# Eight extra stream slots in a hybrid decoder layer: four opened after the scores and four after the values, instead of eight after the values

**Profile.** How to read it: one execution, slowest core, us unless ns; L and a number is a source line. 1 busy time by engine, 2 the same in 40 slices (tenths; PEclk the granted TensorE clock), 3 DMA queues, 4 the chain that set the end, 5 groups by cost and what they waited for, 6 DMA issues and landing times.

```text
span 340.9 us, 4995 instructions; the slowest of 8 cores (336.1 to 340.9 us)
## 1 busy us (share of the span) xinstructions
PE 316.1 (93%) x1780; PEld 236.8 (69%) x1780; DVE 236.6 (69%) x448; ACT 205.9 (60%) x363; POOL 31.1 (9%) x69
## 2 busy tenths in 40 slices
PE   0699997999999999999999989999999999999880
PEld 0367477799888689999995765996456556765540
DVE  0637656473678735567669968877398899749984
ACT  1772355544664434445547794675699998858842
POOL 3006900010010200502000000000000000000000
PEclk9999999999999999999999999999999999999997
DMA  7999483330744290322399999999999999999911
GB/s 151 314 320 312 137 250 118 123 125 0 246 115 133 87 279 11 121 63 62 88 292 304 343 327 339 330 307 301 320 313 333 337 333 314 326 330 328 339 50 31
DMA packets 21221, 76.31 MB, mean 224 GB/s; under 512 B 2379, under 2 KB 2507, under 8 KB 21197
## 3 DMA queue, kind: packets, MB, share of 16 engines
q1 hardware_dynamic: 21117, 75.73, 69.9%
q0 software_dynamic: 80, 0.26, 0.3%
HBM read 75.72 MB, written 0.26 MB: 223 GB/s over the span
## 4 chain that ended last, share of the span: by engine, by line
PE 58%; DMA 24%; ACT 7%; DVE 5%; issue 3%; SPq 1%; ACTq 0%; DVEq 0%
PE bank L1432 15%; PE bank L1434 14%; PE bank L1433 14%; DMA raw<-stream 14%; DMA more<-stream 10%; PE bank L1465 6%; ACT w_h L500 4%; DVE w_l L506 2%; PE bank L1476 2%; PE bank L1724 2%; PE bank L1725 1%; PE bank L1535 1%; PE bank L1536 1%; PE bank L1793 1%; SPq L573 1%
## 5 line engine op out<-in xcount | busy, mean ns | idle before, releaser
L506 DVE TENSOR_TENSOR w_l<-raw,w_h 128x1024 fp32r<-128x1024 f32 x56 | 68.0, 1232 | 21.7 <-ACT w_h L500 21.5
L500 ACT ACTIVATE w_h<-raw 128x1024 fp32r<-128x1024 f32 x56 | 58.3, 1054 | 11.4 <-DMA raw<-stream 7.8
L506 DVE TENSOR_TENSOR w_l<-more,w_h 128x1024 fp32r<-128x1024 f32 x40 | 47.7, 1217 | 9.1 <-ACT w_h L500 8.9
L500 ACT ACTIVATE w_h<-more 128x1024 fp32r<-128x1024 f32 x40 | 41.0, 1050 | 7.7 <-DMA more<-stream 7.2
L1432 PE MATMUL bank<-w_h,x_l 128*128 128x256 f32 x128 | 37.0, 289 | 1.8 <-DVE k_s L1066 1.8
L1434 PE MATMUL bank<-w_h,x_h 128*128 128x256 f32 x128 | 36.1, 282 | 0.0
L1433 PE MATMUL bank<-w_l,x_h 128*128 128x256 f32 x128 | 36.0, 281 | 0.0
L1432 PE MATMUL bank<-w_h,a_l 128*66 128x512 f32 x72 | 33.4, 463 | 1.5 <-DVE a_l L1250 1.3
L1433 PE MATMUL bank<-w_l,a_h 128*66 128x512 f32 x72 | 28.3, 393 | 0.0
L1434 PE MATMUL bank<-w_h,a_h 128*66 128x512 f32 x72 | 28.3, 392 | 0.0
L1432 PE MATMUL bank<-x_h,w_l 128*128 128x512 f32 x64 | 26.4, 412 | 0.0
(11 more groups left out here) (231 smaller groups left out, 725.9 us busy)
## 6 DMA issues: line engine op xcount, KB each, us to landing
raw<-stream SPq DMA_DIRECT2D x82, 512.0 KB, 10.5
more<-stream SPq DMA_DIRECT2D x48, 512.0 KB, 13.8
more_m<-stream SPq DMA_DIRECT2D x12, 512.0 KB, 14.8
cst<-consts SPq DMA_DIRECT2D x1, 364.5 KB, 9.7
h<-own SPq DMA_DIRECT2D x1, 264.0 KB
xot<-own_t SPq DMA_DIRECT2D x1, 264.0 KB, 8.4
k_s<-g_final POOLq DMA_DIRECT2D x1, 256.0 KB, 8.4
out<-h SPq DMA_DIRECT2D x2, 128.0 KB, 2.4
```

The costliest lines, as they stand in the source:

```text
L500: nc.scalar.activation(cut_slot(c)[0], entry(r), ACT.Copy).then_inc(rounded, 1)
L506: nc.vector.tensor_tensor(o_l, entry(r), o_h.bitcast(F32), ALU.subtract).then_inc(split, 1)
```

**Old kernel.**

| | before |
|---|---|
| median of the runs | 342.12 us |
| the profiled execution's span, slowest core | 340.9 us |
| TensorE (PE) busy | 316.1 us, 93% |
| VectorE (DVE) busy; ScalarE (ACT) busy | 236.6 us; 205.9 us |
| DMA moved | 76.31 MB, mean 224 GB/s |
| DMA in 145 to 150, 150 to 155, 155 to 160, 160 to 165 us | 2, 155, 58, 0 GB/s |
| DMA in 175 to 180, 245 to 260, 310 to 320 us | 306, 318, 333 GB/s |
| PE idle before L1432, released by `a_l` of L1250 | 1.3 us |

**Reference program.**

```python
h = x
h = h + hybrid_mixer(rmsnorm(h, g_mix), w_in, b_forget, g_fox, g_moba, w_out)   # two groups of 8 heads
h = h + memory_cross_attention(rmsnorm(h, g_cross), rmsnorm(mem, g_mem), w_q, w_kv, w_o)   # 4 heads
g, u = split(rmsnorm(h, g_ffn) @ w_up)            # two halves of 2816
h = h + (silu(causal_conv3(g)) * u) @ w_down
return rmsnorm(h, g_final)
```

**Change tried.**

`more` keeps its size and place. Its first four slots, which lie over the keys (`k_h`, `k_l`), open at chunk 32 and wait for the last score; its other four, over the values (`v_h`, `v_l`), open at chunk 42 and wait for the last weighted sum. Chunks 36 to 41 go to old `raw` slots, and their issues wait for the splits of chunks 26 to 31. From chunk 46 on an entry takes the slot of the entry 14 places earlier, as before.

```diff
-MORE = 8
-MORE0 = RPOS[("w", WO0)]
+MORE_K, MORE_V = 4, 4
+MORE = MORE_K + MORE_V
+MORE_K0 = RPOS[("w", MEMK0 + 8)]
+MORE_V0 = RPOS[("w", WO0 + 8)]
...
-        if r in (MORE0, MORE_M0):
-            n += MORE if r == MORE0 else MORE_M
+        n += {MORE_K0: MORE_K, MORE_V0: MORE_V, MORE_M0: MORE_M}.get(r, 0)
...
-                if r == MORE0:
+                if r == MORE_K0:
+                    sp.wait_ge(s_done, 10)
+                if r == MORE_V0:
                     sp.wait_ge(y_done, 2 * NPAIR)
```

**Predicted.** TensorE, nearly without gaps from 180 us to 317 us, then the DMA behind the last nine cut chunks bound the kernel. Gains of 1 and 3 us, together about 4: 342.1 less 4 is 338.1 us, range 335.8 to 340.6 us.

**Outcome.** The kernel now needs 0.7% less time.

The changed kernel took 339.37 us (338.36 to 341.21, six runs) where the kernel before, run again beside it, took 341.48 us: 2.1 us less, a ratio of 0.993 with a 95% interval of 0.9904 to 0.9955. The profiled execution's span fell from 340.9 to 337.2 us.

The account below looks back on a forecast made before the run.

Parts of the forecast that it names:

- off the path in the middle: From 180 us to 317 us TensorE has nearly no gaps, so little of some 13 us moved transfer reaches the end.
- ScalarE and chunk 48: Before `a_l`, ScalarE stops waiting for chunk 48, freeing most of the 1.3 us that TensorE idles: 1 us gained.
- how far ahead the stream stays: Stream about 11 us ahead at chunk 48; last entry lands some 10 us earlier and no longer sets the end.
- the end of the down projection: Last nine cut chunks of the down projection, 12.4 us before, need 8.4 to 10.2 us unhindered: 3 us gained.
- The way to a slower kernel: From 150 to 166 us, transfers beside TensorE's busiest stretch slow the cuts: some 1.5 us, 343.6 us; chance 0.04.

**Why the prediction was right in kind and too large by half.**

**The main cause.** Each core's end is the later of two things: what its engines need without waiting, and the landing of the last weight chunks (512 KB each, most of them cut into two parts by ScalarE and VectorE before TensorE uses them) plus about 12 us of work behind them. Before, the weight stream was the later one. The change lets it land the last chunk 2.0 us sooner (191.1 to 189.1 us, counted from the issue of chunk 31 just ahead of the change, mean of eight cores), and TensorE's run over the last nine cut chunks of the down projection shrinks from 12.4 to 10.6 us. That the gain is this wait is shown by a kernel that opens no slot early and only halves the last 14 transfers: it gained as much (ratio 0.9956) as the changed kernel beside it on the same chip (0.996), and there the changed kernel's profile has no wait left in those nine chunks (8.5 us on every core). With the same slots but nothing sent early the ratio was 1.0013. On the chip of the 2.1 us itself the halved transfers weren't tried.

**Right: off the path in the middle.** The forecast held that little of some 13 us of earlier transfer would reach the end, since TensorE has hardly a gap from 180 us to 317 us. So it was: up to eight entries went out early, and 2.1 us came out.

**Right in mechanism: ScalarE and chunk 48, forecast 1 us.** ScalarE stood until chunk 48 landed, and TensorE idled for the `a_l` behind it. After the change this idle time is gone (1.3 us on the profiled core), and issues past it come 0.6 us sooner as a mean of the cores. But the sum had it as a gain by itself, and no run shows it as one: the kernel before with only ScalarE's order changed, so that it no longer stood there, was not faster (ratio 1.0018, 0.999 to 1.0046). In its profile the last nine cut chunks took 10.3 us where another kernel with nothing sent early took 9.4 us on that chip, so the time went into the wait for the stream's end. The test is a weak one: on that chip the wait was worth some 0.3 us, which the interval doesn't exclude, and on the first chip, where it was 0.6 us, it wasn't tried. That it counts only as the stream comes sooner too is argued from this, not shown.

**Wrong: how far ahead the stream stays.** The step that failed is "the last entry, issued at 307.5 us after 18.5 us of queue and transfer, then lands some 10 us earlier and no longer sets the end". (That entry is chunk 127, the last that is cut; two direct ones follow it.) It landed 2.5 us sooner as a mean of the cores, 3.7 us on the slowest, and there it still set the end. The forecast read the depth of the queue at its two ends, 13.7 us at chunk 48 and 18.5 us at the end, and put the first at 2 or 3 us after the change (it was 4.2 us as a mean of the cores); but the lead is lost where the queue between them is shallow.

Issues behind chunk 48 come only 0.6 us sooner, since the engines free the slots hardly sooner, so a lead can't be more than that and the time that a chunk spent queued before, less what its transfer takes. Chunk 76 spent 9.0 us from issue to landing before, and chunk 84 only 8.8 us, the least of all chunks behind chunk 48. A chunk with nothing ahead of it took 3.3 us at least (chunk 24, over the cores of both profiles). So by an estimate from these rows no lead above 8.8 - 3.3 + 0.6 = 6.1 us could get past chunk 84, however early the start. Measured were 4.4 us at chunk 76 and 2.9 us at chunk 84, where chunks still spent 5.2 and 6.6 us. That the surplus is lost on the way is shown by holding four of the eight early chunks back: it took nothing measurable from the gain (ratio 0.9947 on a chip where the kernel before took 338.43 us, against 0.993 and 0.996 for the changed kernel on two others), and chunk 76 landed at the same 102.1 us as in the changed kernel on another of these chips, though chunk 48 had landed 2.1 us later.

**Mis-sized: the end of the down projection, forecast 3 us.** The unhindered time of its last nine cut chunks was put at 8.4 to 10.2 us; it is 8.5 us, measured in a kernel with those transfers halved and again, on a second chip, in the changed kernel itself. But the profile of the change on the first chip needed 10.6 us as a mean of its cores, 1.8 us less than before instead of 3. Together with 0.6 us from ScalarE this is 2.4 us, against the 2.5 us by which the cores of that profile end sooner and the forecast 4 us.

**The way to a slower kernel, transfers that slow the cuts in TensorE's busiest stretch, didn't show.** From 160 to 165 us TensorE started 45 matmuls with the stream at 330 GB/s beside them, and 44 with no stream before. The cuts took as long too: from 150 to 170 us a rounding on ScalarE took 1.06 us and the rest on VectorE 1.24 us, before and after, as means of the eight cores.

Two things stay open. From chunk 82 to the last, the changed kernel's stream took 76.4 us on the first chip and that of the kernel before 75.1 us, which cost 1.3 us of lead. Up to chunk 115, a kernel that sent entries early took longer than one that didn't in the profiles of each of three chips (53.8 and 53.3 us, 53.2 and 52.7 us, 52.6 and 52.2 us). So some 0.5 us may go with the early start, although single cores differ by more than that; where the rest comes from isn't known. And why the kernel before takes 341.5 us on one chip and 338.4 to 338.9 us on two others isn't known; two profiles near it on another chip, one with the other slot map and nothing sent early and one with ScalarE's order changed, move the same 47 entries in 74.2 and 74.3 us.

The Trainium skill, page "DMA: Bandwidth & Descriptors", section "Anatomy of one DMA — SWDGE (gpsimd) path", says that DMA engines don't wait on semaphores and that a wait sits with the issuing sequencer ahead of dispatch. The trace agrees, here for SyncE's queue: chunk 42's slots were free once the last weighted sum was done (166.2 us), but SyncE stood at chunk 41, whose slot was still to be split, until 168.5 us, and issued chunk 42 at 168.9 us.

**What to carry to other kernels.**

An earlier start of a stream reaches the end only up to what its queue holds at the shallowest point on the way: tabulate issue and landing of every entry, and take the least queue time, less what a transfer takes with nothing ahead of it, plus what the issues themselves gain. That is a bound and no forecast: here it is 6.1 us, and 2.0 us came through to the last landing. Then look for the engines' floor behind the stream; a run that halves the transfers of the last stage gives it directly (here 8.5 us for nine chunks) and says what any further prefetch can still bring. A wait closed on a busy engine need not be a gain while another resource sets the end, so test it alone before it enters a sum, in a place where the wait is long enough to be seen.

**What the runs showed of the hardware.**

With all eight cores streaming, the 47 entries after chunk 82 landed at 1.60 us for 512 KB, 328 GB/s per core (47 x 0.524 MB in 75.1 us), on the first chip, and 1.58 us on another. The Trainium skill, page "HBM Reference", section "Specifications (TRN2)", gives about 358 GB/s for a core of a pair; the measured rate stays under it.

A queue that is nearly dry cost more than its depth suggests: on the slowest core a chunk with nothing ahead of it in the queue landed 3.5 us after its issue (chunk 24, in both profiles; 3.3 to 4.7 us over all cores), but chunk 75 of the changed kernel, with one entry ahead of it, took 6.6 us (229.7 to 236.3 us), and the stream moved 170 GB/s from 230 to 235 us with the DMA engines 88% busy.

The metric counts the slowest core, and a core's end varies with its stream: over their runs the cores of one execution had a standard deviation of 1.5 to 1.7 us in the kernels that ended with the stream (the kernel before, and the two edits without gain), and 0.8 to 1.1 us in those whose last transfers came early or were halved; the changed kernel on the first chip, whose end still hung on the stream, lies between with 1.3 us. In the gain itself this hardly shows: beside the kernel before, on one chip, the slowest core of the changed kernel ended 1.4 us sooner (337.0 to 335.6 us) and the mean of the cores 1.2 us (334.7 to 333.4 us).
